# Gated delta rule: the triangular solve begins with 16-token blocks solved on VectorE, in place of product levels on TensorE

### What is the reference?

```python
sol = lax.linalg.triangular_solve(jnp.eye(C, dtype=q.dtype) + m, rhs, left_side=True,
                                  lower=True, unit_diagonal=True)
u, w = sol[..., :dv], sol[..., dv:]
...
def step(S, inp):
    u_c, w_c, a_c, qd_c, kd_c, gl_c = inp
    v_new = u_c - jnp.einsum('bhcd,bhde->bhce', w_c, S)
    o_c = jnp.einsum('bhcd,bhde->bhce', qd_c, S) + jnp.einsum('bhij,bhje->bhie', a_c, v_new)
    S = S * gl_c[..., None, None] + jnp.einsum('bhcd,bhce->bhde', kd_c, v_new)
    return S, o_c
```

### What was edited?

Levels 0 to 3 of the main inverse are replaced. The 64 diagonal blocks of 16 by 16 of a head (eight tiles of eight) are stored to DRAM by eight transfers and fetched so that each block lies in one partition; partitions 0 to 63 hold them for the forward direction, 64 to 127 for the backward one, reversed. VectorE multiplies by beta and solves all 128 systems row by row: 15 steps of two operations, each waiting for the one before. The result goes back by way of DRAM (two transfers out, eight in), is spread into the tiles (`spread_blocks`), and levels 4 to 6 follow as before, at ticks 14 to 22. The meta tokens' small inverse keeps its levels. The blocks take the storage of `inverse_side`. Ahead of the stage, beta is stored and fetched in the blocks' layout, and four of the seven beta tables are no longer made.

```diff
-        level_of = lambda t: ((t - 5) // 3 + 1, (t - 5) % 3) if 5 <= t < 5 + 3 * LAST else (0, 0)
+        level_of = lambda t: ((t - 14) // 3 + BASE, (t - 14) % 3) if 14 <= t < 14 + 3 * (LEVELS - BASE) else (0, 0)
...
+            def send_blocks(h):
+                sp.wait_ge(l_d, 2 * h + 2)
+                dst = blocks_dram.rearrange("(t b j i) -> b j t i", b=TT, j=EDGE, i=EDGE)
+                for b in range(TT):
+                    at = slice(EDGE * b, EDGE * b + EDGE)
+                    sp.dma_start(dst[b, :, :, :], lt[at, :, at]).then_inc(blocks_out, 16)
+
+            def fetch_blocks(h):
+                sp.wait_ge(blocks_out, 16 * TT * (h + 1))
+                if h:
+                    sp.wait_ge(xs, 6 * h)
+                for d in range(2):
+                    sp.dma_start(blocks[64 * d:64 * d + 64, :], blocks_dram.rearrange("(p n) -> p n", n=EE)).then_inc(blocks_in, 16)
+
+            def send_solved(h):
+                sp.wait_ge(solve, SOLVE * h + 2 * EDGE + 2)
+                dst = solved_dram.rearrange("(d p n) -> d p n", d=2, n=EE)
+                sp.dma_start(dst[0, :, :], solved[0:64, :]).then_inc(solved_out, 16)
+                sp.dma_start(dst[1, :, :], system[64:P, :]).then_inc(solved_out, 16)
+
+            def fetch_solved(h):
+                sp.wait_ge(solved_out, 32 * (h + 1))
+                back = solved_dram.rearrange("(e b i c) -> b i e c", b=TT, i=EDGE, c=EDGE)
+                for b in range(TT):
+                    sp.dma_start(blocks[EDGE * b:EDGE * b + EDGE, :].rearrange("p (e c) -> p e c", c=EDGE), back[b, :, :, :])\
+                        .then_inc(solved_in, 16)
...
+                    if b and t == 3:
+                        send_blocks(i - 1)
+                    if b and t == 4:
+                        fetch_blocks(i - 1)
+                    if b and t == 10:
+                        send_solved(i - 1)
+                    if b and t == 11:
+                        fetch_solved(i - 1)
...
+            def system_of(h):
+                step = lambda n: v.wait_ge(solve, SOLVE * h + n)
+                v.wait_ge(blocks_in, 32 * (h + 1))
+                beta = keep["beta_block"][:, h, :]
+                every = lambda a: a.unsqueeze(1).to_broadcast([64, EDGE, EDGE])
+
+                v.tensor_tensor(square(system[0:64, :]), square(blocks[0:64, :]), every(beta[0:64, :]), ALU.mult).then_inc(solve, 1)
+                v.tensor_tensor(square(system[64:P, :]), square(blocks[64:P, ::-1]), every(beta[64:P, ::-1]), ALU.mult).then_inc(solve, 1)
+                step(2)
+
+
+            def solve_rows(h, lo, hi):
+                for j in range(lo, hi):
+                    n = EDGE - 1 - j
+                    step = lambda m: v.wait_ge(solve, SOLVE * h + m)
+                    if j == 0:
+                        v.wait_ge(unit, 2 * h + 2)
+                    part = update[:, 0:n * (j + 1)].rearrange("p (i c) -> p i c", c=j + 1)
+                    step(2 + 2 * j)
+                    v.tensor_tensor(part, square(system)[:, j, j + 1:EDGE].unsqueeze(2).to_broadcast([P, n, j + 1]),
+                                    square(solved)[:, j, 0:j + 1].unsqueeze(1).to_broadcast([P, n, j + 1]), ALU.mult).then_inc(solve, 1)
+                    step(3 + 2 * j)
+                    below = square(solved)[:, j + 1:EDGE, 0:j + 1]
+                    v.tensor_tensor(below, below, part, ALU.subtract).then_inc(solve, 1)
+
+            def turn_back(h):
+                v.wait_ge(solve, SOLVE * h + 2 * EDGE)
+
+                v.memset(solved[64:P, 0:EE:EDGE + 1], 0.0).then_inc(solve, 1)
+                v.wait_ge(solve, SOLVE * h + 2 * EDGE + 1)
+                v.tensor_copy(system[64:P, :], solved[64:P, ::-1]).then_inc(solve, 1)
+
+            def spread_blocks(h):
+                v.wait_ge(solved_in, 16 * TT * (h + 1))
+                both = blocks.rearrange("p (d n) -> p d n", d=2)
+                v.tensor_tensor(own, both[:, 0, :], both[:, 1, :], ALU.add).then_inc(solve, 1)
+                v.wait_ge(solve, SOLVE * h + SOLVE)
+                wide = [P, TT, TT, EDGE]
+                v.tensor_tensor(f_[:, :, :].rearrange("p t (b c) -> p t b c", c=EDGE),
+                                own.rearrange("p (t c) -> p t c", c=EDGE).unsqueeze(2).to_broadcast(wide),
+                                C("own16").unsqueeze(1).unsqueeze(3).to_broadcast(wide), ALU.mult).then_inc(f_up, 2)
+                v.wait_ge(f_up, 6 * h + 2)
                 if h >= 2:
                     v.wait_ge(u_d, 16 * (h - 1))
-                v.transpose(ft[:, h % 2, bs, :], f_[:, bs, :]).then_inc(ft_up, 1)
-                sides(h, 1, bt)
+                v.transpose(ft[:, h % 2, :, :], f_[:, :, :]).then_inc(ft_up, 2)
+                for bt in range(2):
+                    sides(h, BASE, bt)
...
-                        elif 3 <= t < 5:
-                            first_level(i - 1, t - 3)
+                        elif 6 <= t < 10:
+                            if t == 6:
+                                system_of(i - 1)
+                            solve_rows(i - 1, 4 * (t - 6), min(4 * (t - 6) + 4, EDGE - 1))
+                            if t == 9:
+                                turn_back(i - 1)
+                        elif t == 13:
+                            spread_blocks(i - 1)
```

More of the change, by code:

```diff
@@ L46 @@
 LEVELS = 7
+BASE = 4
+EDGE = 2 ** BASE
 NG = 4
@@ L61 @@
 _CONST = [("ident", P), ("ones", P), ("incl", 2 * P), ("sib", LEVELS * P), ("side", LEVELS * P), ("last", P),
-          ("first", P), ("before", P), ("colmask", 4 * 32), ("mlow", 64), ("bit", LEVELS), ("nobit", LEVELS),
+          ("first", P), ("before", P), ("colmask", 4 * 32), ("mlow", 64), ("own16", P // 16), ("bit", LEVELS), ("nobit", LEVELS),
           ("eps", 8), ("blk", NBLK), ("eidx", NE), ("gidx", NG), ("iota", P), ("code", 2 * TT),
@@ L109, in constants @@
     put("mlow", (part < free[:, :64]) & ((part >> 4) == (free[:, :64] >> 4)))
+    put("own16", (part >> 4) == np.arange(P // 16)[None, :])
     put("last", np.repeat(part == P - 1, P, 1))
@@ L191, in input_norm @@
     keep["meta_scalar"] = tabx[:, LEVELS * TT * GH:].rearrange("p (k h) -> p k h", h=GH)
+    keep["beta_block"] = tabx[:, 0:GH * EDGE].rearrange("p (h r) -> p h r", r=EDGE)
     tab, bl, ms = keep["scalar"], keep["beta_level"], keep["meta_scalar"]
@@ L254, in input_norm @@
         zeroed, w_head_in = sem("zeroed"), sem("w_head_in")
+        betas_out, beta_in = sem("betas_out"), sem("beta_blocks_in")
         w_in = [sem(f"w_qkv_in{k}") for k in range(2)]
@@ L345, in _ @@
                         .then_inc(rows_out, 16)
+                sp.dma_start(betas[d, :, :], rows[64 + at:64 + at + GH, P:GW]).then_inc(betas_out, 16)
             bias_load(sp, 1, 0)
+            sp.wait_ge(betas_out, 32)
+            for d in range(2):
+                sp.dma_start(keep["beta_block"][64 * d:64 * d + 64, :, :], betas[d, :, :].rearrange("h (k r) -> k h r", r=EDGE))\
+                    .then_inc(beta_in, 16)
             for p in range(NPAIR):
@@ L358, in _ @@
             sp.wait_ge(rows_out, 16 * 6)
+            sp.wait_ge(beta_in, 32)
             sp.wait_ge(xn_out, 16 * TT)
@@ L765, in _ @@
             ins.then_inc(g_dve, 1)
-            for k in range(LEVELS):
-                if k:
-                    v.wait_ge(g_dve, 15 + 2 * k)
+            for k in range(BASE, LEVELS):
+                if k > BASE:
+                    v.wait_ge(g_dve, 15 + 2 * (k - BASE))
                 v.tensor_scalar(nbit[:, :, :], real(96), C("nobit")[:, k:k + 1], None, ALU.mult).then_inc(g_dve, 1)
-                v.wait_ge(g_dve, 16 + 2 * k)
+                v.wait_ge(g_dve, 16 + 2 * (k - BASE))
                 v.scalar_tensor_tensor(bl[:, k, :, :], real(64), C("bit")[:, k:k + 1], nbit[:, :, :], ALU.mult, ALU.add).then_inc(g_dve, 1)
@@ L824, in deltanet @@
         ml = sb("M_level_T", [P, TT, P])
+        flat_d = d_[:, :, :].rearrange("p a t -> p (a t)")
+        EE = EDGE * EDGE
+        blocks, system, solved = flat_d[:, 0:EE], flat_d[:, EE:2 * EE], flat_d[:, 2 * EE:3 * EE]
+        update, own = flat_d[:, 3 * EE:3 * EE + 64], flat_d[:, 3 * EE + 64:3 * EE + 64 + TT * EDGE]
+        square = lambda a: a.rearrange("p (j i) -> p j i", i=EDGE)
+        scratch = io["y"].rearrange("n d -> (n d)")
+        blocks_dram, solved_dram = scratch[0:64 * EE], scratch[64 * EE:192 * EE]
+        SOLVE = 2 * EDGE + 3
         u_ = sb("inverse_T_beta", [P, 2, 2, P])
@@ L1013, in gram_of @@
                 if h:
-                    pe.wait_ge(ft_up, 14 * h - 2 + bt + 1)
-                    pe.wait_ge(f_up, 12 * h - 2 + bt + 1)
+                    pe.wait_ge(ft_up, 8 * h - 2 + bt + 1)
+                    pe.wait_ge(f_up, 6 * h - 2 + bt + 1)
                 for j in range(NI):
@@ L1034, in level_x @@
             def level_x(h, k, bt):
-                pe.wait_ge(ml_d, 14 * h + 2 * k + bt + 1)
-                pe.wait_ge(d_d, 12 * h + 2 * (k - 1) + bt + 1)
-                if k == 1:
```

(58 more changed lines are left out.)

8 lines of the change are left out of this document (5 added, 3 removed).

### What does the profiler show before the change?

One profiled execution on the slowest core, in us unless ns is written; L12 is line 12 of the kernel. 1 busy time (PEld: TensorE's weight loads), 2 busy tenths in 40 slices (PEclk: granted clock), 3 DMA queues, 4 the chain that ended last, 5 costly groups with the idle time before them and its releaser, 6 DMA issues. The chain is left out here.

```text
span 2523.4 us, 26381 instructions
## 1 busy us (share of the span) xinstructions
PE 2280.3 (90%) x9088; PEld 1398.1 (55%) x9088; DVE 1140.5 (45%) x2205; ACT 691.5 (27%) x1761; POOL 768.8 (30%) x817
## 2 busy tenths in 40 slices
PE   5999998889989898989887739999999979999987
PEld 3566665666767676767666514444444444444443
DVE  5444453778686768676766310002112443111116
ACT  2333343334444444444443310000000001111110
POOL 7212300446363636363636300003010401321200
PEclk9999999989999999999998769999999979999999
DMA  7201101100111011101010043221123428888845
GB/s 243 74 14 47 34 26 50 43 30 26 38 38 51 26 36 41 50 27 51 26 35 15 19 188 110 77 75 57 59 84 96 192 106 298 339 323 315 313 161 204
DMA packets 100825, 254.47 MB, mean 101 GB/s; under 512 B 42800, under 2 KB 62576, under 8 KB 87120
## 3 DMA queue, kind: packets, MB, share of 16 engines
q1 hardware_dynamic: 84160, 232.71, 26.6%
q0 software_dynamic: 16528, 20.00, 2.5%
HBM read 234.72 MB, written 36.80 MB: 108 GB/s over the span
## 5 line engine op out<-in xcount | busy, mean ns | idle before, releaser
L971 PE MATMUL gdn_bank<-hT,w_head 128*128 128x347 f32 (+2 forms) x1408 | 494.0, 497 | 8.6 <-PEq L154 4.9
L971 PEld LDWEIGHTS gdn_bank<-hT,w_head 128*128 128x128 f32 x1408 | 265.5, 197 | 166.1 <-issue 69.0
L2236 PE MATMUL tail_bank<-tail_arena 128*128 128x512 f32 x544 | 244.4, 603 | 2.2 <-DVE tail_arena L1972 1.2
L1544 POOL TENSOR_TENSOR gdn_inverse_T_side<-gdn_inverse_T,con 128x512 f32<-128x512 f32 x96 | 158.8, 1657 | 253.8 <-DVE gdn_inverse_T L1430 192.6
L2086 PE MATMUL tail_bank<-hT,tail_arena 128*128 128x512 f32 x512 | 225.2, 598 | 0.0
L1535 POOL TENSOR_TENSOR gdn_M_level_T<-gdn_M_T,con 128x512 f32<-128x512 f32 x112 | 160.0, 1430 | 133.9 <-DVE gdn_M_T L1399 104.9
L432 PE MATMUL front_bank<-hT,front_arena 128*128 128x347 f32 (+5 forms) x512 | 178.5, 494 | 0.0
L2236 PEld LDWEIGHTS tail_bank<-tail_arena 128*128 128x128 f32 x544 | 102.6, 194 | 120.4 <-issue 120.4
L2086 PEld LDWEIGHTS tail_bank<-hT,tail_arena 128*128 128x128 f32 x512 | 98.0, 192 | 121.8 <-issue 121.8
L1829 DVE SCALAR_TENSOR_TENSOR tail_arena<-tail_arena,tail_bank 128x512 f32<-128x512 f32 x32 | 20.6, 684 | 299.9 <-PE tail_bank L2104 299.9
L297 POOL DMA_DIRECT2D front_arena<-in_bias x192 | 102.0, 541 | 150.8 <-DVE front_arena L672 148.9
(11 more groups left out here) (345 smaller groups left out, 3759.1 us busy)
## 6 DMA issues: line engine op xcount, KB each, us to landing
tail_arena<-in_w_gate_up SPq DMA_DIRECT2D x34, 2048.0 KB, 8.7
tail_arena<-in_w_down SPq DMA_DIRECT2D x34, 1024.0 KB, 11.7
w_head<-in_w_gdn SPq DMA_DIRECT2D x32, 512.0 KB, 4.0
tail_arena<-in_w_merge SPq DMA_DIRECT2D x16, 1024.0 KB, 5.1
tail_arena<-in_w_merge SPq DMA_DIRECT2D x16, 768.0 KB, 4.4
gdn_decay_rows<-s_rows SPq DMA_DIRECT2D x8, 1024.0 KB, 5.7
gdn_decay_tiles<-s_rows SPq DMA_DIRECT2D x128, 64.0 KB, 3.5
tail_arena<-s_y SPq DMA_DIRECT2D x8, 1024.0 KB, 12.5
```

Source lines behind the costliest of these rows:

```text
L971: ins = pe.matmul(abank(n)[:, 0:hi - lo], w[:, ld % 2, c, :], hT[:, c, lo:hi], start=(c == 0), stop=(c == DC - 1))
L1544: g.tensor_tensor(et[:, bs, :], ft[:, h % 2, bs, :], four(side(k)), ALU.mult).then_inc(et_d, 1)
L2236: ins = pe.matmul(bank[2 + b % 2][:, :], xT[:, b % 2, c, :], w_up[b % RING][:, c, :], start=(c == 0), stop=(c == DC - 1))
```

### What were the times without the change?

| what | value |
|---|---|
| median of 3 runs | 2529.7 us (2516.01 to 2530.0) |
| the profiled execution's own time | 2525.22 us |
| its span in the profile | 2523.4 us |
| TensorE busy over the span | 2280.3 us (90%) |
| VectorE | 1140.5 us (45%) |
| ScalarE | 691.5 us (27%) |
| GpSimd | 768.8 us (30%) |
| 923 to 1040 us (full rounds) | TensorE 108.02, VectorE 85.49, ScalarE 53.46, GpSimd 61.52 us; granted clock 1.00 |
| 1272 to 1400 us (last inversion) | TensorE 104.06, VectorE 80.84 us; granted clock 0.92 |
| 1400 to 1490 us (scan without projections of k, q and v) | TensorE 54.10, VectorE 26.74 us; granted clock 0.72 |

### Did it help?

Change in run time: -3.2%.

The changed kernel takes 2444.28 us (median of 4 runs, 2442.55 to 2447.82), against 2525.86 us for the kernel before (4 runs, 2516.01 to 2530.0): a ratio of 0.9684, 95% interval 0.9651 to 0.9718, or 81.6 us less. The forecast was 2462 us.

The account below looks back on a forecast made before the run. It took TensorE to set the pace in the delta-rule stage, with the first and last rounds bound by latency. 110 us removed, less 7 us in each of six full rounds (42 us), left 68 us: 2462 us, range 2410 to 2520 us.

Parts of the forecast that it names:

- The claim that TensorE sets the pace in full rounds: Delta-rule stage, 923 to 1040 us: TensorE, busy 108.0 of 117 us against VectorE's 85.5, was taken to set the pace.
- the 180 us or so that it listed as leaving VectorE: Delta-rule stage: VectorE loses 48 level updates and 16 first levels, some 180 us; no separate gain in the sum.
- The removed products: TensorE in the delta-rule stage: levels 1 to 3 removed, 107 us of products, worth 80 us in six full rounds.
- The solve: VectorE's ordered queue, mostly four ticks: 24 us of VectorE against 15 us of TensorE; 5 us a head lost.
- The trips through DRAM: Two trips a head in 64-byte pieces, some 8 and 11 us, hidden but for about 2 us a head.
- The first and last rounds: First and last solving rounds, bound by latency, should give back about as much, say 30 us.
- The slower case: VectorE stands 8 us at both arrivals in eight heads, holes lower the clock: about 2570 us; slower by over 1%, chance 0.08.

### Why was the prediction right in its direction and, by luck, near in its size?

**The main cause.** The kernel fell from 2525.86 to 2444.28 us because the first levels' work beside the products left VectorE, ScalarE and GpSimd, and because 96 matrix instructions a round left TensorE. "Six full rounds" are those in which one head is projected, one inverted and one scanned at once. Taking the levels' work off VectorE, ScalarE and GpSimd and putting the solve there, with as many products on TensorE as before, brought the kernel from 2526.23 to 2467.97 us, 58 us less; taking the products away as well brought 24 us more. In the six full rounds these are 39.1 and 22.7 of 61.8 us. Taking the products out of the kernel before and leaving all else gave 22.3 us, perhaps less, as its rounds were read from the fastest of four executions. With the solve in place, the larger share is thus what the products had round them, and not the products. With no solve in the levels' place, what they had round them was worth 42.5 us and the products 48.1 us.

**The claim that TensorE sets the pace in full rounds.** This was the step that failed. It was read from a busy share (108.0 of 117 us), and it made the forecast count TensorE's removed work and put at nothing the 180 us or so that it listed as leaving VectorE. The kernel before had a hole in each round: VectorE made the first level of two groups of tiles one after the other (4.4 and 4.8 us), TensorE stood 3.3 us for it in five of six full rounds, and 3 of the 6 ran at a granted clock of 0.96 or 0.97. In the round from 795.4 us TensorE was busy 2.72 of the 6 us from 819 us, and the clock was 0.72 in the 6 us behind them. Replacing the levels by the solve at the same number of matrix instructions shortened TensorE's idle time in six rounds from 51.9 to 24.0 us and its busy time, through the clock, from 700.2 to 689.0 us: the 39.1 us. VectorE went from 90 to 76 us a round and GpSimd from 64 to 40. The dead products that kept the count the same had no waits of their own, so part of the 39.1 us is the real products' waiting: 17.3 us for the first level's mask and 6.0 us for ScalarE's copies. The comparison without products on either side points the same way: 39.5 us less, of which 18.8 us were TensorE's wait for the scan's state behind the first level in VectorE's queue (32.7 to 13.9 us). That VectorE's first level carries the most is read from these waits; no run took it out by itself, nor the later updates, ScalarE's copies or GpSimd's masks.

**The removed products, sized at 80 us in the full rounds.** Too much. They were sized by the busy time of their groups, 13.4 us a round. A row of eight such instructions in the timeline takes 1.05 us, though each is given 275 ns: by this they start 0.11 us apart, and a group's busy time counts the tail of each row, which the next operation runs under. 96 at 0.11 us are 10.6 us, an estimate, and dead products in their place raised TensorE's busy time by 8.6 us a round. The Trainium skill says why such an end is to be read with care (Perfetto Trace Analysis, section "Tensor Engine Instruction (MATMUL, LD_WEIGHTS)": the profiler estimates the end from the instruction's size and a delay of SBUF and does not observe it). The trace fits it, with 275 ns given to instructions that start 0.11 us apart, but does not show how far the given end is off. Of the 51.8 us that the products took of TensorE in six rounds (689.0 against 637.2 us) only 22.7 us became gain, since without them TensorE has nothing to run while VectorE solves. With the solve left out too, the same products were worth 48.1 us.

**The solve, sized at 5 us a full round lost.** Right in size and in kind, but not by its working. Without the solve a round was 4.8 us shorter; with its multiplications tripled, 8.5 us longer. The reason is the one given: its ticks are bound by VectorE (busy 15.56 of 18 us), and the scan's state waits in the same queue. But the 5 us do not follow from the estimate beside them, 24 us of VectorE against 15 us of TensorE in the four ticks, which would be 9 us; the trace has 15.56 and 13.40 us in 18 us. Nor does the solve cost this much by itself: with dead products to run in its ticks (TensorE busy 17.46 of 18 us) it cost 3.4 us in all six rounds. Its operations took a mean of 175 to 180 ns for 15 elements and 222 to 226 ns for 63, near the 0.22 us assumed. The trace agrees for these multiplications and subtractions. By the trace alone 48 elements more cost 46 or 47 ns, so most of an operation's time does not depend on its size.

**The trips through DRAM, sized at 2 us a full round.** They cost nothing that can be measured: with every transfer left out, six full rounds took 690.4 us against 690.3. The blocks land in time: by medians a transfer took 0.43 to 0.60 us to issue and 1.5 to 2.3 us to land. In the round from 883.2 us the first trip is issued from 898.92 to 904.77 us and its data used at 912.06 us, the second from 927.70 to 934.26 us and used at 944.62 us.

**The first and last rounds, put at 30 us.** They gave 8.1 and 11.4 us (and 1.1 us ahead of them). The 30 us had no sum behind them, only that these rounds, bound by latency, should give about as much as the others. In the last inversion TensorE's waits for masks did fall (8.2 to 2.0 us), but those for the scan's state and residual rose (5.4 us for the residual before; 5.2 us for the state and 8.1 us for the residual after). In the first one little changed in kind (7.9 to 5.9 us for masks). The solve explains only part of the miss: without it and its transfers these two stretches were 3.3 and 3.2 us shorter. The rest stays open.

**The slower case**, about 2570 us, did not come. It needed VectorE to wait 8 us for the blocks at each of the two arrivals from DRAM, and it waited at neither in the full round above. Its other half was real in small: where TensorE stood while VectorE solved, the granted clock fell to 0.91, and to 0.78 with the solve's multiplications tripled.

In sum the forecast had 80 us gained and 42 us lost in the full rounds, 38 us in all, where 61.8 us were found: 42.5 us for the levels' other work, which it left out, and 48.1 us for the products, less 28.8 us for the solve and its transfers. The ends made good part of the difference: 30 forecast, 20.6 found. That 2462 us came within 18 us of the measured 2444.28 us is luck to this extent: a product term too large and a term put at nothing went opposite ways.

### What carries over to other kernels?

An engine that is busy nine tenths of a round does not by that set its length: ask what stands in the other tenth, and whether the engines beside it have crowded stretches. Work moved from one engine to another should be put where the first still has something to run; the same solve cost 3.4 us in six rounds where TensorE had dead products beside it and 28.9 us where it had none. To learn what removed work was worth, put it back dead: one run split an 82 us gain in two. But dead work waits for nothing, so take the work out of the kernel before as well, and compare the two kernels without it.

### What did the runs show of the hardware?

Transfers in pieces of 64 bytes cost less than was feared. Each head's blocks went out in 1,024 such pieces, and the solved ones came back in 2,048, by eight transfers each way of 0.43 and 0.45 us issue (medians); from issue to landing took 1.5 us for these stores and 2.2 us for these loads, and no measurable time of the kernel.

The granted clock followed the holes within a round. In the changed kernel it was 1.00 in 883 to 912 us, 0.91 while TensorE was busy 13.40 of 18 us, 0.90 in the next 17 us with TensorE busy throughout. With the solve's multiplications tripled, the stretch with TensorE busy 14.42 of 24 us had 0.78. So a hole of VectorE's making is paid for twice, once as idle time and once as slower products behind it.

Some operations of VectorE ran faster in the kernel where GpSimd had less to do: the scaled copy of the inverse's transpose, unchanged in the kernel, took 643 ns on average before and 501 ns after, with GpSimd busy 64 and 42 us a round. Others did not: an update from PSUM (128x512) took 684 and 686 ns, and a mask (128x512) 806 and 948 ns, though those are of other levels in part. That GpSimd is the cause was not tested.
